# VectorE's first block of key picks moved from ahead of the index sums to behind the latent units' masks

### Which function is being tuned?

```python
def latent_attention(qd, kvd, kr, ...):          # units B of the kernel
    q = (rmsnorm(qd, q_norm_g) @ w_uq)...         # rope on the last 32 of 96
    kv = (rmsnorm(kvd, kv_norm_g) @ w_ukv)...
    def block(blk, qb):
        _, _, mask = chunk_mask(blk, s_len)
        logits = jnp.einsum('bqhd,bshd->bhqs', qb, k) * scale
        logits = jnp.where(mask[None, None], logits, -jnp.inf)
        p = jax.nn.softmax(logits, axis=-1)
        return jnp.einsum('bhqs,bshd->bqhd', p, v)

def indexed_sparse_attention(q, k, v, q_idx, k_idx, w_idx):
    n_sel = min(TOPK_MAX, s_len // 4)             # 64
    def block(blk, qb, qib, wb):                  # 128 queries
        t, _, mask = chunk_mask(blk, s_len)
        score = jax.nn.relu(jnp.einsum('bqhd,bsd->bqhs', qib, k_idx))   # units I
        score = jnp.einsum('bqhs,bqh->bqs', score, wb)                  # the index sums
        score = jnp.where(mask[None], score, -jnp.inf)
        top_val, top_idx = lax.top_k(score, n_sel)                      # the key picks
        logits = q . k[top_idx] * scale - slopes * dist                 # units C
        return softmax(logits) @ v[top_idx]
```

### What was edited?

In VectorE's `attention`, which runs once for each of the two layers, the call that picks the keys of block 0 moves behind the masks of the two latent units. Everything that VectorE does from the first sum of I10 to the mask of B10 comes ahead of it; no instruction is added, removed or altered.

```diff
                 rope_latent(layer)
                 combine(layer, 1)
-                select_keys(layer, 0)
                 index_add(layer, "I10")
                 store_normed(layer, "A01")
                 index_add(layer, "I11")
                 bias(layer, "B00")
                 bias(layer, "B10")
+                select_keys(layer, 0)
                 store_squares(layer, "A11")
                 bias(layer, "D00")
                 store_normed(layer, "A11")
```

### Where does the old version spend its time?

How to read it: one execution, slowest core, us unless ns; L and a number is a source line. 1 busy time by engine, 2 the same in 40 slices (tenths; PEclk the granted TensorE clock), 3 DMA queues, 4 the chain that set the end, 5 groups by cost and what they waited for, 6 DMA issues and landing times.

```text
span 2109.1 us, 26253 instructions
## 1 busy us (share of the span) xinstructions
PE 2022.2 (96%) x9511; PEld 1659.9 (79%) x9516; DVE 1642.2 (78%) x2014; ACT 1342.5 (64%) x1862; POOL 66.0 (3%) x103
## 2 busy tenths in 40 slices
PE   8978999997899999999999999999999999999998
PEld 7756788885678888888888888888877887787886
DVE  5777777786769999999999999999986655556554
ACT  4354444445548888888888888888865445655443
POOL 0000000000000000000000000000000000000000
PEclk8988999998999999999999999999999999999999
DMA  9923588681159999999999999999985554424551
GB/s 397 376 80 135 196 313 312 259 305 66 63 213 386 371 384 372 385 372 388 375 377 389 369 386 365 386 372 389 411 331 219 181 194 152 154 78 160 180 193 47
DMA packets 83528, 584.16 MB, mean 277 GB/s; under 512 B 9440, under 2 KB 10080, under 8 KB 15184
## 3 DMA queue, kind: packets, MB, share of 16 engines
q1 hardware_dynamic: 71264, 516.98, 63.5%
q0 software_dynamic: 9696, 59.15, 7.4%
q10 hardware_dynamic: 2448, 6.42, 0.9%
HBM read 576.75 MB, written 5.77 MB: 276 GB/s over the span
## 4 chain that ended last, share of the span: by engine, by line
PE 88%; DVE 7%; DMA 2%; ACT 2%; issue 1%; POOL 0%; ACTq 0%; DVEq 0%
PE ps L677 27%; PE ps L653 17%; PE ps L655 17%; PE ps L654 17%; DMA Z<-in_ada 2%; PE ps L973 1%; PE ps L1167 1%; PE ps L935 1%; PE ps L783 1%; PE ps L598 1%; DVE ps L2319 1%; DVE xt_words L2348 1%; PE ps L709 1%; PE ps L950 1%; DVE weights_low L2087 0%
## 5 line engine op out<-in xcount | busy, mean ns | idle before, releaser
L2652 DVE TENSOR_TENSOR weights_low<-ring,weights_high 128x1024 fp32r<-128x1024 f32 x668 | 794.3, 1223 | 50.6 <-ACT weights_high L1762 41.8
L1762 ACT ACTIVATE weights_high<-ring 128x1024 fp32r<-128x1024 f32 x668 | 705.0, 1060 | 79.1 <-PE ps L655 64.2
L1371 ACT ACTIVATE weights_high<-ring 128x1024 fp32r<-128x1024 f32 x298 | 314.0, 1059 | 295.9 <-PE ps L677 206.4
L2087 DVE TENSOR_TENSOR weights_low<-ring,weights_high 128x1024 fp32r<-128x1024 f32 x298 | 361.8, 1223 | 166.3 <-ACT weights_high L1371 164.3
L653 PE MATMUL ps<-weights_high,xt_high 128*128 128x512 f32 x932 | 374.5, 402 | 2.3 <-DVE xt_low L2669 1.2
L655 PE MATMUL ps<-weights_high,xt_low 128*128 128x512 f32 x932 | 364.5, 391 | 0.0
L654 PE MATMUL ps<-weights_low,xt_high 128*128 128x512 f32 x932 | 363.7, 390 | 0.0
L653 PE MATMUL ps<-weights_high,hT_high 128*128 128x512 f32 x688 | 268.9, 391 | 1.2 <-DVE hT_low L2662 1.2
L655 PE MATMUL ps<-weights_high,hT_low 128*128 128x512 f32 x688 | 267.8, 389 | 0.0
L654 PE MATMUL ps<-weights_low,hT_high 128*128 128x512 f32 x688 | 267.7, 389 | 0.0
L677 PE MATMUL ps<-weights_high,xt_high 128*128 128x512 f32 x900 | 253.2, 404 | 0.9 <-ACT xt_high L1390 0.9
(11 more groups left out here) (300 smaller groups left out, 1585.8 us busy)
## 6 DMA issues: line engine op xcount, KB each, us to landing
ring<-in_stream SPq DMA_DIRECT2D x483, 1024.0 KB, 5.6
Z<-in_ada POOLq DMA_DIRECT2D x40, 1024.0 KB, 6.8
Z<-in_ada SPq DMA_DIRECT2D x4, 1024.0 KB, 11.4
result_store<-arena POOLq DMA_DIRECT2D x7, 512.0 KB, 7.7
ring<-in_ada SPq DMA_DIRECT2D x2, 1024.0 KB, 18.4
arena<-in_ada SPq DMA_DIRECT2D x2, 1024.0 KB, 25.4
Z<-in_dil POOLq DMA_DIRECT2D x1, 2048.0 KB, 9.8
Z<-in_na POOLq DMA_DIRECT2D x1, 2048.0 KB, 11.8
```

Source lines behind the costliest of these rows:

```text
L1371: act.activation(WH[:, p % SPLITS, :], ring[:, chunk % RING, half * PIECE:(half + 1) * PIECE], ACT.Copy).then_inc(hi_ready, 1)
L1762: act.activation(WH[:, slot, :], raw, ACT.Copy).then_inc(m["hi_ready"], 1)
L2087: nc.vector.tensor_tensor(WL[:, p % SPLITS, :], ring[:, chunk % RING, half * PIECE:(half + 1) * PIECE], WH[:, p % SPLITS, :].bitcast(F32), ...
L2652: nc.vector.tensor_tensor(WL[:, slot, :], raw, WH[:, slot, :].bitcast(F32), ALU.subtract).then_inc(m["lo_ready"], 1)
```

### What were the times without the change?

| what | value |
|---|---|
| median of 3 runs | 2112.98 us (2106.33 to 2115.78) |
| the profiled execution | 2110.77 us, span 2109.1 us |
| TensorE matmuls busy | 2022.2 us (96%) |
| VectorE busy | 1642.2 us (78%) |
| ScalarE busy | 1342.5 us (64%) |
| chain that ended last | PE 88%, DVE 7%, DMA 2%, ACT 2%, issue 1% |

### What was predicted before the run?

VectorE was taken to bound the attention where the change acts. 6.0 - 1.85 - 0.5 = 3.65 us and 6.0 - 0.16 = 5.85 us, some 9.5, plus about 0.5 for TensorE, made 10 us over 2113: 2123 us, range 2117 to 2128.

### What happened to the run time?

Slower: a run takes 0.67% more time than it did.

| what | before | after |
|---|---|---|
| median | 2109.07 us (2106.33 to 2115.78) | 2123.74 us (2119.41 to 2127.76) |
| ratio, 95% interval | | 1.0067 (1.0051 to 1.0083) |
| profiled execution | 2110.77 us, span 2109.1 us | 2120.19 us, span 2118.5 us |

The account below looks back on a forecast made before the run.

Parts of the forecast that it names:

- the picks fill a wait in their old place: Before the sums of I10, both attentions: block 0's picks, 6.0 us each, fill time VectorE would wait for ScalarE's relu anyway.
- cost their full 6.0 us behind the masks: Behind the latent masks, ahead of A11's store: VectorE's order is full, so the picks cost 6.0 us in each attention.
- The strongest way to the other side: Not slower, 2113 us: sums' inputs come early, later picks fill TensorE's waits, both moves cancel; no separate chance given.
- The gain in front: Sums and latent masks come forward by only 1.85 us in the first attention and 0.16 us in the second.
- its 0.5 us for that stretch: First attention, before the mask of D10: a gap of 0.51 us swallows some of the picks' cost, 0.5 us subtracted.
- for TensorE coming out of a longer idle stretch: On TensorE: about 0.5 us added to some 9.5 us, as an estimate.

### Why was the prediction right in its way and short in its size?

**The main cause.** The first block's picks, 6.0 us of VectorE in each of two attentions, were moved out of a wait into a full stretch. In their old place VectorE had to wait anyway for ScalarE's relu of the index scores, and the trace of the changed kernel shows that wait bare: 4.10 us idle in each attention. In the new place nothing waits long enough to hide them. Taking the picks away altogether gained only 0.12% on the kernel before (ratio 0.9988, 0.9975 to 1.0002; 2.5 us of 12, not clear of zero), while the change lost 0.67% (1.0051 to 1.0083; 14.1 us). The path on VectorE from the combination of the difference units (A) to the mask of C00, the first unit that reads the picks, grew from 28.2 and 27.2 us to 34.2 us in both, 13.0 us in all. VectorE took its orders as they were written: the picks that could have run stood behind the sums that could not. The Trainium skill, in "PSUM — Partial Sum Buffer", section "Engine vs sequencer instructions", calls VectorE's queue strict FIFO, and the trace agrees, with 4.10 us idle ahead of 6.0 us of ready work.

**The mechanism was forecast rightly.** The prediction said that the picks fill a wait in their old place, give back only a small gain there, and cost their full 6.0 us behind the masks. With TensorE's gaps filled by 32 idle matmuls, so that none of its slow steps lay on the path, all three hold: that path is 31.43 us in both attentions, 4.19 us above the 27.24 us of the kernel before's second attention, and 4.19 is 6.0 less a gain of 1.81. The strongest way to the other side, that the two moves cancel, did not come.

**The gain in front was 1.81 us in both attentions, not 1.85 and 0.16.** From the combination to the first sum VectorE took 7.59 and 7.58 us before and 5.78 and 5.77 us after. The 0.16 us came from an execution in whose second attention TensorE's index scores ran at a granted clock of 0.59 of full speed and took 3.16 us against 1.89 in the first, so that the relu was late; the picks hid that. So the order costs 2 x (6.0 - 1.81) = 8.4 us, less the 1.0 us by which a slow stretch of TensorE had already lengthened the first attention of the kernel before: 7.4 us, where the prediction had 9.5, from which its 0.5 us for that stretch is already taken.

**The term that was mis-sized is the 0.5 us added "for TensorE coming out of a longer idle stretch".** No row of the kernel before priced it. By the traces it is 13.0 - 7.4 = 5.6 us: with 32 idle matmuls in TensorE's gaps the changed kernel's path was 31.4 us in both attentions, 7.4 us over before in all, and without them 13.0 us over. Only a part of it stands where the prediction put it, behind the longer idle stretch. In the profiled execution of the change 2 x 2.05 = 4.1 us of the 5.6 come ahead of the moved picks: the scores of the latent units (B) took 5.33 us against 2.79, at a granted clock of 0.50, and the mask of B10 waited 1.97 us for them in each attention. So it came 13.9 us behind the combination, against 11.8 us with the 32 idle matmuls and 13.6 us in the kernel before, and the gain in front was gone. The held store is no cause of that, since the kernel without the picks had the same 5.33 us in its first attention. What the empty place took away is slack: before, that mask stood 153.02 - 147.47 - 2.79 = 2.76 us behind the end of these scores, so by an estimate from these rows scores of 5.33 us would have ended just ahead of it; neither profile of the old order had them slow. Why TensorE is slow there in some executions and not in others stays open: its waits ahead of these scores, 1.59 and 0.68 us, are the same in both kernels. The other 1.5 us come behind the picks: they hold the store of A11, the values of B00 wait 6.6 us for the output bank, and TensorE's granted clock is then at 0.50, the lower of its levels of 1.2 and 2.4 GHz. The view of busy time by stretch shows it for the changed kernel, second attention (stretch, its length, then busy us and count of PE, PEld, DVE, ACT, POOL, then granted clock, DMA share, GB/s):

```profile
540.50:547.00 6.50, 0.00 (x0) 0.00 (x0) 6.02 (x21) 0.00 (x0) 1.01 (x1) 0.59 0.00 0
547.00:551.80 4.80, 4.50 (x20) 4.13 (x20) 4.59 (x11) 1.04 (x2) 0.00 (x0) 0.50 0.02 3
```

and the same view for the kernel with 32 idle matmuls, where the clock is back at 1.00 when the values start:

```profile
536.60:542.30 5.70, 5.70 (x23) 2.47 (x23) 5.32 (x17) 0.00 (x0) 1.01 (x1) 0.86 0.00 0
542.30:547.20 4.90, 4.22 (x38) 3.99 (x38) 4.69 (x11) 2.93 (x11) 0.00 (x0) 1.00 0.00 0
```

The Trainium skill, in "TensorE: Matmul & The Clock Gate", section "Part 1: The HAM clock gate (the "warmup" mystery)", says that "the default state is throttled, and activity releases the throttle"; the trace agrees, with 0.50 after 6.5 us without a matmul and 1.00 after 5.7 us full of them.

**Where the slow stretch falls differs between executions.** A second profile of the changed kernel has a path of 68.7 us in both attentions together, against 68.5 in the first, and so again some 5.8 us over the 62.9 us of the kernel with 32 idle matmuls, but made up otherwise: the latent scores ran fast, 1.7 us came from a late relu in the first attention, which the picks no longer hid, and 4.1 us from behind the held store, where the values of B10 took 3.67 us against 2.06. Eight idle matmuls ahead of the latent scores made these fast and gained nothing (1.0070, 1.0052 to 1.0088): the values of B10 took 3.67 us in both attentions, and one relu was late. The times alone do not separate the part of the clock: the change has 1.0067 and 1.0060 in its two measurements, the kernel with 32 idle matmuls 1.0045 (1.0029 to 1.0061), and the intervals overlap. The split rests on the paths of a few profiled executions, which vary elsewhere too: that of the changed kernel was as a whole only 9.4 us longer than that of the kernel before, and that of the kernel with 32 idle matmuls only 0.3 us shorter than the changed kernel's, since behind the second path, where no edit acts, it took 5.3 us more.

**The held store is not the whole cause.** With the picks five calls later, behind the store of B00, TensorE's long wait ahead of the values of B00 was gone, and 0.35% of loss stayed (1.0021 to 1.0049).

**The chances, and luck.** The forecast of 10 us lay at 0.47%, just inside the bound of half a per cent, and "within" got the larger chance, 0.51 against 0.46; what came is slower by over 0.5%. With both terms at their measured size the sum is 7.4 + 5.6 = 13.0 us, or 0.6%. That the forecast of 2123 us lies within 1 us of the measured 2123.74 is luck: it was counted from 2113 us, 4 us above the median before of all six executions, and an order's term 2.1 us too large stood against a clock's term 5.1 us too small. The 24 idle matmuls alone, without the 8, were not tried, and the kernel before was not tried with its own slow stretch filled.

### What carries over to other kernels?

Work that stands in a wait for another engine is free there up to the wait's length; before it is moved, find what the order behind it waits for, and price only what would come forward. Such work also hides another engine's slow stretches: here index scores slow by 1.3 us cost the old order nothing and the new one 1.7 us. At the new place price it in full, and look at what it holds: a store that keeps a TensorE bank costs its delay and then the slower clock behind the gap. Read such a price from more than one execution or from both copies of a stage, since a single trace can hide a microsecond or two of the clock's chance in a wait.

### What did the runs show of the hardware that I had not expected?

The slow stretch of TensorE is not mended where it shows. In the changed kernel eight idle matmuls brought the scores of the latent units from 5.33 to 2.79 us, and the values of the latent unit B10 behind the next gap took 3.67 us in both attentions, so the path was no shorter: 71.1 us against 68.5, of which 1.7 us is a late relu ahead of these matmuls. Only with the gap of 6.6 us filled as well did it fall to 62.9 us.
